# Reordering the second half's token-major input projections of a hybrid decoder layer

## What was changed

In the second half of the tokens the order of the token-major products becomes: the four with the gate columns, the four with keys and values, and the four with latents. The step "gates" now stands before the last product of keys and values, and the two "lru_norm" steps follow that product together. The transposes of gate rows to columns ("cols") and of the keys ("ktm"), which stood after the list, become steps before the last latent transpose. The wait for all latents moves to just before the early key products. The product with DEC goes to PSUM bank 3 in place of 2. VectorE's copies for the columns now come before those for the keys, and its final scaling of the RG-LRU output (lru_scale) moves behind the first chunk's weighing. The gate rows lie at other addresses of the same SBUF tensor.

```diff
--- before.py
+++ after.py
@@ -101,10 +101,10 @@
         LTOFF = ((15680, 16704, 17728, 18752, 5120), (0, 1024, 2048, R5 + 2048, 4096))
         LT = [[at(R5 + 1024 * f, 1024)] + [at(o, 1024) for o in LTOFF[f]] for f in range(2)]
 
-        ROW_F = ROW_LF = ROW_T = at(6144, 1024, MLH)
-        ROW_I = ROW_T2 = at(7168, 1024, MLH)
-        ROW_L = ROW_RS = at(8192, 1024, MLH)
-        ROWS4 = at(9216, 1024)
+        ROW_F = ROW_LF = ROW_T = at(4096, 1024, MLH)
+        ROW_I = ROW_T2 = at(5120, 1024, MLH)
+        ROW_L = ROW_RS = at(3072, 1024, MLH)
+        ROWS4 = at(1024, 1024)
         ROW_M = at(R5 + 2048, 1024, MLH)
         ROW_B = at(10240, 1024, MLH)
         KTM = at(20480, 2048).rearrange("p (m n) -> p m n", m=2)
@@ -321,27 +321,31 @@
         step("lru_gates", 0)
         step("F", 1, 1)
         step("lru_gates", 1)
+        step("T", 4, 1)
+        step("gelu_sigs", 0)
+        step("T", 5, 1)
+        step("T", 6, 1)
+        step("lru_decay", 0)
+        step("T", 7, 1)
         step("T", 4, 0)
-        step("gelu_sigs", 0)
+        step("lru_root", 0)
         step("T", 5, 0)
-        step("lru_decay", 0)
         step("T", 6, 0)
-        step("T", 7, 0)
-        step("lru_root", 0)
-        for i in range(4, NT):
-            step("T", i, 1)
         step("lru_squares", 0)
         step("gates", 0)
+        step("T", 7, 0)
+        step("lru_norm", 0)
+        step("lru_norm", 1)
         step("T", 4, 2)
-        step("lru_norm", 0)
         step("T", 5, 2)
+        step("row_exps", 0)
         step("latent", 4)
-        step("lru_norm", 1)
         step("T", 6, 2)
         step("latent", 5)
-        step("row_exps", 0)
         step("T", 7, 2)
         step("latent", 6)
+        step("cols", 0)
+        step("ktm", 0)
         step("latent", 7)
         NPROJ = len(PROJ)
 
@@ -463,6 +467,7 @@
 
             sp.wait_ge(latt_sb, NT)
             sp.wait_ge(yr_sq, 2)
+            sp.wait_ge(cols_ps, 3)
             sp.dma_start(KT[NOPE:QK, :, :], KPT[NOPE:QK, :].unsqueeze(1).broadcast_to([ROPE, H, S])).then_inc(kr_sb, 16)
             sp.wait_ge(yr_rstd, 2)
             sp.wait_ge(yr_done, 1)
@@ -627,10 +632,35 @@
                 ins.then_inc(yr_ps, 1)
 
 
+            def ktm_turns():
+                for m in range(2):
+                    for half in range(2):
+                        pe.wait_ge(proj_act, NPROJ - 3 + 2 * m + half if 2 * m + half < 3 else NPROJ)
+                        for q in range(4):
+                            i = 4 * half + q
+                            ins = turn(ps[4 + 2 * m + half][:, q * P:(q + 1) * P], KTOK[:, i, m * P:(m + 1) * P])
+                        ins.then_inc(ktm_ps, 1)
+
+            def cols_turns():
+                pe.wait_ge(rows_done, 5)
+                pe.wait_ge(yr_rstd, 2)
+                for half in range(2):
+                    for q in range(4):
+                        i = 4 * half + q
+                        ins = turn(ps[half][:, q * P:(q + 1) * P], ROWS4[:, i * P:(i + 1) * P])
+                    ins.then_inc(cols_ps, 1)
+                for h in range(MLH):
+                    ins = pe.matmul(ps[3][:, h * NT:(h + 1) * NT], SEL[:, h * P:(h + 1) * P], DEC[:, :], start=True, stop=True)
+                ins.then_inc(cols_ps, 1)
+
             n = 0
             for kind, a, b in STEPS:
                 if kind == "turn":
                     norm1_turn(a)
+                elif kind == "cols":
+                    cols_turns()
+                elif kind == "ktm":
+                    ktm_turns()
                 elif kind == "latent":
                     latent_turn(a)
                 elif kind == "gates":
@@ -644,27 +674,6 @@
                     n += 1
 
 
-            for m in range(2):
-                for half in range(2):
-                    pe.wait_ge(proj_act, NPROJ - 3 + 2 * m + half if 2 * m + half < 3 else NPROJ)
-                    for q in range(4):
-                        i = 4 * half + q
-                        ins = turn(ps[4 + 2 * m + half][:, q * P:(q + 1) * P], KTOK[:, i, m * P:(m + 1) * P])
-                    ins.then_inc(ktm_ps, 1)
-
-            pe.wait_ge(rows_done, 5)
-            pe.wait_ge(latt_sb, NT)
-            pe.wait_ge(yr_rstd, 2)
-            for half in range(2):
-                for q in range(4):
-                    i = 4 * half + q
-                    ins = turn(ps[half][:, q * P:(q + 1) * P], ROWS4[:, i * P:(i + 1) * P])
-                ins.then_inc(cols_ps, 1)
-            for h in range(MLH):
-                ins = pe.matmul(ps[2][:, h * NT:(h + 1) * NT], SEL[:, h * P:(h + 1) * P], DEC[:, :], start=True, stop=True)
-            ins.then_inc(cols_ps, 1)
-
-
             def kv_proj(j, bank):
                 if j < 16:
                     h, half = j // 2, j % 2
@@ -675,6 +684,7 @@
                 ins.then_inc(kv_ps, 1)
 
 
+            pe.wait_ge(latt_sb, NT)
             pe.wait_ge(wu_in, 16)
             for j in range(KV_EARLY):
                 if j < 4:
@@ -1448,13 +1458,6 @@
                     lru_scan(1)
                 elif kind == "gates":
                     gate_rows_scan()
-            lru_scale()
-
-            for j in range(4):
-                dve.wait_ge(ktm_ps, j + 1)
-                m, half = j // 2, j % 2
-                dve.tensor_copy(KTM[:, m, half * 512:(half + 1) * 512], ps[4 + j][:, :]).then_inc(ktm_sb, 1)
-
             col = COL[:, :].rearrange("p (i k h) -> p i k h", i=NT, k=4)
             for half in range(2):
                 dve.wait_ge(cols_ps, half + 1)
@@ -1462,8 +1465,13 @@
                     ins = dve.tensor_copy(col[:, 4 * half + q], ps[half][:, q * P:(q + 1) * P].rearrange("p (k n) -> p k n", k=4)[:, :, 0:MLH])
                 ins.then_inc(cols_sb, 1)
             dve.wait_ge(cols_ps, 3)
-            dve.tensor_copy(DECB[:, :], ps[2][:, 0:MLH * NT]).then_inc(cols_sb, 1)
+            dve.tensor_copy(DECB[:, :], ps[3][:, 0:MLH * NT]).then_inc(cols_sb, 1)
             dve.wait_ge(cols_sb, 3)
+
+            for j in range(4):
+                dve.wait_ge(ktm_ps, j + 1)
+                m, half = j // 2, j % 2
+                dve.tensor_copy(KTM[:, m, half * 512:(half + 1) * 512], ps[4 + j][:, :]).then_inc(ktm_sb, 1)
 
             for j in range(KV_EARLY):
                 dve.wait_ge(kv_ps, j + 1)
@@ -1490,6 +1498,7 @@
 
             decay_args(0)
             weigh(0)
+            lru_scale()
             for c in range(NT):
 
                 dve.wait_ge(upd_ps, c + 1)
@@ -1857,7 +1866,7 @@
             for f in range(2):
                 pool.wait_ge(gelu_sig, f + 1)
                 pool.tensor_tensor(RG[:, f, :], RG[:, f, :], LT[f][4], ALU.mult).then_inc(gelu_done, 1)
-            pool.wait_ge(proj_ps, job("T", NT - 1, 0) + 1)
+            pool.wait_ge(lru_y, 2)
             pool.memset(ROWS4, 0.0).then_inc(rs_set, 1)
             for i in range(4, NT):
                 krope(i)
```

## What the kernel has to compute

```python
hn = rmsnorm(x, norm1_g)
proj = hn @ w_in                              # 1024 x 1024 by 1024 x 1960
mq, mk, mv, mo, mi, mf, rx, rg, cq, ckv, kr = jnp.split(proj, SPLIT_POINTS, axis=-1)
y_m = mlstm(mq, mk, mv, mi + ml_i_bias, mf + ml_f_bias, mo, ml_norm_g)
y_r = rmsnorm(rglru(rx, rg, conv_w, conv_b, w_r, b_r, w_i, b_i, lam), lru_norm_g)
y_a = rmsnorm(mla(cq, ckv, kr, q_norm_g, w_uq, kv_norm_g, w_ukv, cos, sin), mla_norm_g)
x = x + jnp.concatenate([y_m, y_r, y_a], axis=-1) @ w_out
x = x + hier_moe(rmsnorm(x, norm2_g), ...)    # 32 experts, two per token
return rmsnorm(x, final_norm_g)

# mlstm, per chunk of tokens; b, m_row and the exponentials are the "gate rows"
b = cumsum(log_sigmoid(f_pre)); D = b[j] - b[s] + log_i[s]
m_row = max(max_s D, b + m); s = (q k^T) * exp(D - m_row)
num = s v + exp(b + m - m_row) * (C q); C = decay * C + (ws * v)^T k
# mla: q = rmsnorm(cq) @ w_uq; k, v = rmsnorm(ckv) @ w_ukv; rotary part from kr
```

## Baseline

| what | before |
|---|---|
| median of 3 runs | 1144.98 us (1144.69 to 1145.98) |
| profiled execution: time, span | 1145.31 us, 1143.1 us |
| TensorE (PE) busy | 1026.3 us, 90% of the span |
| VectorE (DVE), ScalarE (ACT), GpSimd (POOL) busy | 409.9, 319.8, 117.2 us |
| mean granted TensorE clock | 0.943 |
| PE busy from 235 to 240 us | 0.91 us |
| PE busy from 255 to 260 us | 2.45 us |
| row scans on VectorE begin | at 228.58 us |
| 8 early key products (L671) | 7.02 us from 264.07 us |
| first mLSTM chunk, first matmul (L693) | at 271.95 us |
| granted clock, 270 to 275 us, then 300 to 305 us | 1.00, 1.00 |

### One profiled run, no edit

How to read it: one execution, slowest core, us unless ns; L and a number is a source line. 1 busy time by engine, 2 the same in 40 slices (tenths; PEclk the granted TensorE clock), 3 DMA queues, 4 the chain that set the end, 5 groups by cost and what they waited for, 6 DMA issues and landing times.

```text
span 1143.1 us, 14938 instructions
## 1 busy us (share of the span) xinstructions
PE 1026.3 (90%) x5364; PEld 712.9 (62%) x5364; DVE 409.9 (36%) x928; ACT 319.8 (28%) x782; POOL 117.2 (10%) x225
## 2 busy tenths in 40 slices
PE   6999999988988999999998993799999999999930
PEld 3564444645655676666555573688888888888820
DVE  1222142646561564554445327211111111111138
ACT  2233124542453453443333210111111111111123
POOL 1010003021035000000000000110010101010131
PEclk9999999998799999999999995799999999999975
DMA  9507000003000500110001166199999999999357
GB/s 348 116 1 294 0 0 1 1 1 83 1 19 1 202 1 1 37 38 19 19 38 54 42 236 221 51 334 345 346 348 342 341 334 341 340 353 347 117 181 285
DMA packets 115868, 176.64 MB, mean 155 GB/s; under 512 B 14192, under 2 KB 83184, under 8 KB 115824
## 3 DMA queue, kind: packets, MB, share of 16 engines
q1 hardware_dynamic: 108624, 159.28, 40.5%
q0 software_dynamic: 7200, 16.79, 4.0%
HBM read 151.40 MB, written 33.03 MB: 161 GB/s over the span
## 4 chain that ended last, share of the span: by engine, by line
PE 84%; DVE 5%; ACT 4%; DMA 3%; issue 2%; POOL 1%; SPq 0%; DVEq 0%; POOLq 0%; ACTq 0%
PE ps L924 20%; PE ps L844 10%; PE ps L577 10%; PE ps L935 10%; PE ps L551 7%; PE ps L580 7%; PE ps L815 5%; PE ps L790 5%; PE ps L671 2%; PE ps L754 1%; PE ps L875 1%; DMA out<-mem 1%; PE ps L693 1%; DMA mem<-in_w_in 1%; PE ps L724 1%
## 5 line engine op out<-in xcount | busy, mean ns | idle before, releaser
L924 PEld LDWEIGHTS ps<-mem 128*128 128x128 f32 x2048 | 235.5, 193 | 16.1 <-issue 16.1
L924 PE MATMUL ps<-mem 128*128 128x128 f32 x2048 | 235.8, 276 | 0.9 <-DVE mem L1733 0.9
L551 PE MATMUL ps<-ident,mem 128*128 128x128 f32 (+1 forms) x848 | 119.8, 283 | 33.4 <-DVE mem L1343 8.1
L551 PEld LDWEIGHTS ps<-ident,mem 128*128 128x128 f32 (+1 forms) x848 | 102.4, 145 | 73.9 <-issue 44.5
L577 PE MATMUL ps<-mem 128*128 128x512 f32 (+2 forms) x384 | 132.0, 503 | 4.7 <-ACT mem L983 2.5
L844 PE MATMUL ps<-mem 128*128 128x512 f32 x256 | 120.1, 605 | 5.5 <-DVE mem L1577 2.7
L935 PE MATMUL ps<-mem 128*128 128x512 f32 x256 | 115.7, 595 | 0.0
L577 PEld LDWEIGHTS ps<-mem 128*128 128x128 f32 x384 | 73.0, 192 | 59.7 <-issue 52.5
L1201 ACT ACTIVATE mem<-ps,nmx 128x512 f32<-128x512 f32 (+3 forms) x96 | 55.1, 577 | 144.7 <-DVE nmx L1549 83.7
L1738 DVE TENSOR_TENSOR mem<-mem,ps 128x256 f32<-128x256 f32 x32 | 13.5, 421 | 203.4 <-PE ps L924 203.4
L580 PE MATMUL ps<-mem 128*128 128x512 f32 x192 | 83.4, 592 | 0.0
(11 more groups left out here) (297 smaller groups left out, 966.7 us busy)
## 6 DMA issues: line engine op xcount, KB each, us to landing
mem<-in_w_gate SPq DMA_DIRECT2D x32, 1024.0 KB, 7.2
mem<-in_w_up SPq DMA_DIRECT2D x32, 1024.0 KB, 9.6
mem<-in_w_down SPq DMA_DIRECT2D x32, 1024.0 KB, 11.7
expert_rows<-mem SPq DMA_DIRECT2D x64, 256.0 KB, 4.1
mem<-in_x SPq DMA_DIRECT2D x16, 512.0 KB, 4.6
expert_rows<-mem SPq DMA_DIRECT2D x15, 512.0 KB, 5.3
mem<-in_w_in SPq DMA_DIRECT2D x2, 2048.0 KB, 13.5
mem<-in_w_out SPq DMA_DIRECT2D x1, 4096.0 KB, 12.7
```

The source lines that it names most:

```text
L551: return pe.transpose(out, in_, IDENT[0:n, 0:n])
L924: ins = pe.matmul(ps[2 + 2 * u + g][:, m * P:(m + 1) * P], WGU[w][:, g, k, m * P:(m + 1) * P], XGT[u][:, k, :], start=(k == 0), stop=(k == ...
```

## A guess before measuring

TensorE was taken to bound this stretch, but for two waits; 5.6 + 1.3 + 0.8 = 7.7 us saved, with the slow stretch coming again, gave 1137 us, range 1127 to 1140.

## Measured

Faster: a run takes 1.1% less time than it did.

| what | before | after |
|---|---|---|
| median, beside each other | 1144.2 us (17 runs, 1132.89 to 1147.32) | 1127.06 us (17 runs, 1120.91 to 1137.81) |
| ratio | | 0.9893, 95% interval 0.9862 to 0.9923 |
| profiled execution: time, span | 1145.31, 1143.1 us | 1136.25, 1134.0 us |
| mean granted clock of that execution | 0.943 | 0.943 |

The kernel became faster by 12.2 us going by the ratio (1144.2 times 0.0107), with 8.8 to 15.8 us as the interval. Both kernels spread over some 15 us from run to run, which is more than the change itself is worth; the profiled execution of the changed kernel is one of its slower ones.

What follows compares the result with a forecast made beforehand.

Steps and rivals of the forecast that it cites:

- likeliest case: First chunks: the stretch at clock 0.50 comes again, costing about 10.8 us, for 1137.3 us; chance 0.55.
- the first wait: TensorE's 5.58 us wait for the first normalised latents, behind VectorE's gate-row scans: 5.6 us would go.
- the last one: TensorE's 2.55 us wait for the last tile's latents: about 1.2 us left, 1.3 us gained.
- transposes that ran slowly after the first: Slow transposes behind the long wait for the first latents: some 0.8 us more gained.
- Two more table loads on ScalarE: Added loads on ScalarE, claimed to be hidden behind the products.
- The scaling of the RG-LRU output: 2.48 us on VectorE before the first state update: hidden by a slow TensorE, costing a fast one 1 to 2.
- the second case: First chunks: closed waits prevent the slow stretch, 10.8 us more go and 1.5 come back, for 1128 us.
- strongest way: Slow stretch comes again and lasts four more chunks, 20 us longer, about 1157 us; chance of slower 0.03.

## Looking back

### Why the prediction was right in its schedule and off in its likeliest case

**The main cause.** TensorE used to stand idle for 5.58 us at 236 to 241 us of the span, because VectorE, in its program order, had to finish the scans over the gate rows (last step at 240.62) before it could normalise the first latents. With the gate columns computed first, that step is at 233.73, beside products, and TensorE finds the latents ready. Compared at equal mean granted clock, the whole change is worth 7.2 to 8.6 us (1144.4 against 1137.2 us at 0.944, 1132.9 against 1124.3 at 0.954), 7.9 by straight lines of time against mean clock through all runs. The new order alone, with the transposes of rows and keys left at the end, keeps 4.4 to 6.1 us of it (5.4 by the lines); the later part alone, under the old order, is worth 2.3 us (2.4), though its runs had so low a clock that their median of 1145.08 us showed no gain. When 6.9 us of repeated scans were put ahead of the first latents in the changed kernel, TensorE waited 4.95 us there again, and the median rose from 1129.15 to 1141.07 us, 4.6 us of it at equal clock.

**The schedule's sum was near, its terms less so.** The sum was 5.6 us for the first wait, 1.3 us for the last one, and 0.8 us for transposes that ran slowly after the first: 7.7 us. The first mLSTM chunk in fact starts 9.4 us sooner, at 262.53 in place of 271.95. The first wait gave 5.3 us, for another of 0.30 us came up behind it, with the gate rows' exponentials now ahead of ScalarE's work on the latents. The last gave 1.75 us, from 2.55 to 0.80. The slow work behind the long wait gave 1.4 us, because four of the products that sum the squares of the RG-LRU output ran at the low clock there too, besides the transposes (granted clock 0.66 from 240 to 245 us before, 1.00 after). And a wait of 0.63 us ahead of the gate transposes went, which no term of the sum had. With 0.2 us by which the two executions were apart at 175 us already, this is 9.3 of the 9.4 us. The idle time that went is thus 7.7 us, and it is this that the 7.2 to 8.6 us at equal clock are to be held against, since the low clock behind the wait is part of the mean that is held equal. That the prediction's 7.7 is the same figure is partly luck: it has 0.8 us of slow work and 0.3 us too much for the first wait, and lacks 0.45 us of the last wait and the 0.63 us.

**The hidden costs were small.** Two more table loads on ScalarE, 1.28 us each, delayed no product: TensorE is busy without a gap from 180 to 240 us. The scaling of the RG-LRU output, 2.48 us on VectorE, moved ahead of the first state update; it had been priced at 1 to 2 us where the clock is full. In the changed kernel no wait of TensorE names it, in the slow execution or in the one of 1125.8 us, but in both the clock was low where the scaling fell. With three spare products around the first chunk, and the clock full there, TensorE waited 0.46 us at the end of a chain that the scaling had held up; with eight more spare products in the first four chunks it had no such wait.

**The likeliest case missed, by its step on the clock.** The prediction saw that the clock falls to 0.50 (1.2 GHz) as the first chunk begins, and held two cases: the slow stretch comes again with the length of the one trace, for 1137.3 us (0.55), or it vanishes, for 1128. It took the lower clock for a property of the schedule, with one length. The runs show that one and the same kernel has it long or short: in two executions of the changed kernel the chunks spent some 37 us and 3.4 us at 0.50, and took 65.1 and 49.5 us, for times of 1136.25 and 1125.8 us. Measured was a median of 1127.06 us, 10 us under the point of 1137 and only just within the range of 1127 to 1140, since 11 of those 17 runs had a mean clock of 0.951 or more. That it fell inside the range, and next to the 1128 of the second case, is luck: it hung on how many of the runs had a high clock, and the other stages have low clocks of their own, some 94 and 103 us in these two executions. The mean clocks of the kernel before spread in the same way, with 16 of 35 runs at 0.947 or less, against 10 of 29 for the changed one; in which stages, its one trace does not tell. The Trainium skill, "TensorE: Matmul & The Clock Gate", Part 1, says that the number of slow matmuls at a kernel's start varies from run to run of the same kernel. These runs show the same kind of variation in the middle of a kernel, with 37 and 3.4 us at the low clock, far more than a few matmuls.

**The difference of the medians has two parts.** When both kernels were run beside each other a second time, the means were 1139.6 us (35 runs) and 1129.2 (12 runs), 10.4 us apart, with mean clocks of 0.9482 and 0.9505. The kernel before loses 11.5 us when its clock goes from 0.954 to 0.944, so 0.0023 of clock is 2.6 us, and 7.8 are left for the schedule. In the first comparison the medians were 17.1 us apart and the ratio gave 12.2; runs of the kernel before fell more often into the upper group there (10 of 17 at 1143.77 us or more). That the closed wait itself makes low clocks rarer is not shown: with the wait put back 7 of 12 runs had 0.947 or less, with the new order alone 6 of 12.

**The way to a slower kernel.** The prediction's strongest way was that the slow stretch lasts four chunks longer, for 1157 us. It did last longer in the profiled execution, by some 13 us, and that took back 6.2 us of the 9.4; the kernel was still faster.

### What to carry to other kernels

When an engine waits for something small, look at what the producer does before it in its own program order: here long scans over 4 partitions stood ahead of two short normalisations, and to compute the scans' inputs first cost one new wait of 0.30 us. Move it early enough to lie beside long products on the other engine. Where a kernel has stretches at the low clock, one trace does not tell how long such a stretch is. To see what a schedule is worth, compare runs of the same mean granted clock; to see what the kernel takes, keep the median too, for a change can shift the clocks. With the transposes of rows and keys moved forward under the old order, the kernel was 2.3 us better at equal clock, yet the ratio in all was 1.0034, since 9 of its 12 runs had a clock of 0.942 or less.

### What the runs showed of the hardware

TensorE's granted clock stayed at 0.50 although the engine was busy by every record: 100% from 265 to 300 us in the changed kernel's profiled execution. It had fallen some 2 us behind a wait of 0.87 us, and through the slow stretch the engine had matmuls of 4 to 128 rows and 65 to 130 columns with wide ones of 512 columns between them; another execution of the same kernel had the clock back after 3.4 us. With spare products of 512 columns around the first chunk the clock was 1.00 all through this stage, and that kernel took 1125.05 us (4 runs), below the 1129.15 of the one without, measured on another chip. With about 8.6 us more work than the changed kernel it took 1131.89 us, only 2.7 us above, and the spread of its runs was 6 us in place of 17. The clock also fell behind a plain wait: behind 4.95 us of idle time a product that takes 5.75 us took 6.90.
